# Reordering the first stage of a hybrid mLSTM, Fourier and pooling backbone: loads, spills, gates and V

### What is the reference?

```python
D_MODEL, SEQ, CTX_LEN, GRID_W = 1024, 1024, 256, 64      # float32 throughout
# layer 0 (even)
mod_x = silu(c) @ ada_w[0] + ada_b[0]                    # shift, scale, gate: 3 x 1024
mod_c = silu(c_ctx) @ ada_w[0] + ada_b[0]
hx = rmsnorm(x, norm_g[0]) * (1 + scale_x) + shift_x     # 1024 tokens
hc = rmsnorm(ctx, norm_g[0]) * (1 + scale_c) + shift_c   # 256 tokens
p = h @ win                                              # q, k, v, o, z_a, u_b, z_b, 16 gate columns
q, k = silu(short_conv(p[..., :2 * D_A]))                # conv of width 3 over tokens; 4 heads of 256
h = mlstm_bidir(q, k, v, gates)                          # context first, then the 1024 tokens
y_a = rmsnorm(sigmoid(o) * h) * head_g * silu(z_a)
y_b = fourier_mix(u_b) * silu(z_b)                       # fft2 over tokens and group channels, then fw[g]
x = x + gate_x * (concat(y_a, y_b) @ wout)
# layer 1 (odd): multi-scale grid pooling, silu gate, wout; then the final rmsnorm
```

### Which lines change?

Modulation weights are loaded between the x tiles; `tr` stands ahead of `dft` for each tile, and the last `dft` is put off until the shift product. st1 has a buffer per tile, and seven of the eight spills are issued on ScalarE's queue; the loads of the gates and of the first tiles of K and V wait for the spills whose buffers they take. ScalarE writes h_hi straight from hx, with scale and bias. In the shared loop K's product stands ahead of that of the gates. The modulation columns of layer two (`mod2`) and the rest of the gate work come behind V of the first head. In the last head V stands ahead of K. The spilled st1 is loaded without waiting for hw_scratch, which is read later, and the spilled K and V of two heads are loaded back after the first weights of the query stage. g_rows and row_of get a place of their own, and `rows` is made inside the Fourier stage.

```diff
     for h in KV_ORDER:
-        t += [("k", 2 * h), ("k", 2 * h + 1), ("v", h, 0), ("v", h, 1)]
+        k, v = [("k", 2 * h), ("k", 2 * h + 1)], [("v", h, 0), ("v", h, 1)]
+        t += v + k if h == KV_ORDER[-1] else k + v
...
-            jobs_s += [("dft", i), ("tr", i)]
-        jobs_s += [("tr", NCX + i) for i in range(NCC)]
+            jobs_s += [("tr", i), ("dft", i)]
+        jobs_s[-1:] = [("tr", NCX + i) for i in range(NCC)] + [("dft", NCX - 1)]
...
+        def kv_jobs(pos):
+            if pos == 0:
+                return k + v + [("mod2", 0)]
             if pos == 1:
+                return k + [("cols", n) for n in range(3)] + v + [("trw", 0), ("trw", 1)]
+            if pos == 2:
+                return [k[0], ("trw", 2), k[1], ("trw", 3)] + v
+            return v + k
...
+        def spill(eng, i):
+            RT.read(eng, ("dft", i))
+            rows = st1_dram[:].rearrange("(q b) n -> b q n", b=FB)
+            for b2 in range(2):
+                eng.dma_start(rows[2 * i + b2, 0:2 * WIN_W, :], st1[i][b2 * 2 * WIN_W:(b2 + 1) * 2 * WIN_W, :]
+                              ).then_inc(st1_spilled[i], 16)
...
-            for i in range(2, NCX):
+            load_x(2)
+            for i in range(3, NCH):
+                load_ada(i - 3)
                 load_x(i)
...
-            for i, blocks in enumerate((0, 1, 1, 2, 2, 2, 2, 0)):
-                spill(i)
-                for n in range(blocks):
-                    load_ada(more + n)
-                more += blocks
-            for n in range(more, 2 * KB):
+            for n in range(KB, NB_ADA):
                 load_ada(n)
+            for i in range(2):
+                sp.wait_ge(st1_spilled[i], 32)
             load(("gates",))
+            for i in range(2, 4):
+                sp.wait_ge(st1_spilled[i], 32)
             load(("k", 2 * a))
+            for n in range(NB_ADA, 2 * KB):
+                load_ada(n)
+            spill(sp, NCX - 1)
             RA.wait(sp, ("shift",))
...
-            load(("k", 2 * d))
-            for i in range(2):
-                sp.wait_ge(hw_spilled[i], 16 * NWT)
-            for i in range(3):
-                sp.wait_ge(st1_spilled[i], 32 * len(range(i, NCX, 3)))
+            for i in range(5, NCX):
+                sp.wait_ge(st1_spilled[i], 32)
+            RA.wait(sp, ("trw", 1))
             for at_g in range(2):
                 load_spilled(at_g)
-            load(("k", 2 * d + 1))
             for half in range(2):
                 load(("v", d, half))
+            for m in range(2):
+                load(("k", 2 * d + m))
...
-            for i in range(2):
-                sp.dma_start(k_t[2 + i][:], kt_dram[i]).then_inc(kv_back, 16)
-                sp.dma_start(v_tok[2 + i][:], vt_dram[i]).then_inc(kv_back, 16)
             for i in range(RING):
                 load(TILES[TI[("q", 0)] + i])
...
                 if h == 0:
+                    for i in range(2):
+                        sp.dma_start(k_t[2 + i][:], kt_dram[i]).then_inc(kv_back, 16)
+                        sp.dma_start(v_tok[2 + i][:], vt_dram[i]).then_inc(kv_back, 16)
                     sp.wait_ge(pv_done, NCH)
...
                 squares(i + 2)
-                if i == 2:
+                if i % 2 == 0:
+                    turned(i)
+                if i:
+                    spill(act, i - 1)
+                if i == 1:
                     act.wait_ge(c_vec, 16)
...
             for k in range(KB):
-                act.wait_ge(ht_done, k + 1)
-                act.activation(h_hi[:, k, :], h_t[k % 2][:], ACT.Copy).then_inc(h_high, 1)
+                act.activation(h_hi[:, k, TC:TA], hx[:, k, TC:TA], ACT.Identity, scale=gain[:, 0, k:k + 1],
+                               bias=mod[:, SHIFT0, k:k + 1])
+                act.activation(h_hi[:, k, 0:TC], hx[:, k, 0:TC], ACT.Identity, scale=gain[:, 1, k:k + 1],
+                               bias=mod[:, SHIFT0C, k:k + 1]).then_inc(h_high, 1)
```

More of the change, by code:

```diff
@@ L79, in weight_tiles @@
     for h in KV_ORDER:
-        t += [("k", 2 * h), ("k", 2 * h + 1), ("v", h, 0), ("v", h, 1)]
-    t += [("wa", 0), ("wb", 0), ("w128",)]
-    for g in range(1, GROUPS):
+        k, v = [("k", 2 * h), ("k", 2 * h + 1)], [("v", h, 0), ("v", h, 1)]
+        t += v + k if h == KV_ORDER[-1] else k + v
+    for g in range(GROUPS):
         t += [("wa", g), ("wb", g)]
+        t += [("w128",)] if g == 1 else []
     t += [("zb", m) for m in range(KB)]
@@ L249, in program @@
             x_lo.append(r(f"x_lo{i}", [P, D], F32R))
-        st1 = [r(f"st1_{i}", [DFT_M, D]) for i in range(3)]
+        st1 = [at(f"st1_{i}", [DFT_M, D], F32, HR - (8 if i < 4 else 6) * size([P, D]) + i * size([P, D])) for i in range(5)]
+        st1 += [r(f"st1_{i}", [DFT_M, D]) for i in range(5, NCX)]
         tab2[0] = r("tab2_0", [P, P])
@@ L397, in program @@
         jobs_f += [("yb", GROUPS - 1)]
[L398 to L410, removed]
-            if pos == 1:
[L412 to L418, removed]
@@ L419, in program @@
-        jobs_a += jobs_f + [("rows",)]
+        FIRST, LAST = KV_ORDER[0], KV_ORDER[3]
+        ST2_AT = {("v", KV_ORDER[2], 2): (0,), ("kc", 2 * LAST): (4, 5)}
+        ST2_AT.update({("v", LAST, n): (1 + n,) for n in range(3)})
+        jobs_a = [("shift",), ("mods",), ("kx", 2 * FIRST), ("kc", 2 * FIRST), ("gx",), ("gc",)]
+        def kv_jobs(pos):
+            h = KV_ORDER[pos]
+            k, v = [("k", 2 * h + i) for i in range(2)], [("v", h, n) for n in range(3)]
+            if pos == 0:
+                return k + v + [("mod2", 0)]
+            if pos == 1:
+                return k + [("cols", n) for n in range(3)] + v + [("trw", 0), ("trw", 1)]
+            if pos == 2:
+                return [k[0], ("trw", 2), k[1], ("trw", 3)] + v
+            return v + k
@@ L420, in program @@
+        for pos in range(HEADS):
+            for job in kv_jobs(pos):
+                if job[0] != "k":
+                    jobs_a += [job]
+                elif job[1] != 2 * FIRST:
+                    jobs_a += [("kx", job[1]), ("kc", job[1])]
+                last = ("kc", job[1]) if job[0] == "k" else job
+                jobs_a += [("st2", G_ORDER[at_g]) for at_g in ST2_AT.get(last, ())]
+        jobs_a += jobs_f
         RA = Ring("pair", sem, [p[:] for p in ps], jobs_a)
@@ L511, in program @@
         std_done, hn_done, x_high, x_low = [sem(n) for n in ("std_done", "hn_done", "x_high", "x_low")]
-        st1_spilled = [sem(f"st1_spilled{i}") for i in range(3)]
+        st1_spilled = [sem(f"st1_spilled{i}") for i in range(NCX)]
         acc_done, mod_read = sem("acc_done"), sem("mod_read")
@@ L615, in load_ada @@
                              ).then_inc(ada_landed[n % NB_ADA], 16)
[L617 to L623, removed]
             def load_spilled(at_g):
@@ L710, in _ @@
             RA.wait(sp, ("st2", G_ORDER[-1]))
+            load_fw(0)
+            load(("wb", 1))
+            load_fw(1)
             load(("w128",))
[L712 to L717, removed]
+            for i in range(2):
+                sp.wait_ge(hw_spilled[i], 16 * NWT)
             for g in range(2, GROUPS):
@@ L721, in _ @@
                 load(("wb", g))
+                part = (hw_hi, hw_lo)[g - 2]
+                sp.dma_start(part.bitcast(F32), hw_dram[g - 2]).then_inc(hw_landed[g - 2], 16)
             for m in range(RING):
@@ L917, in _, with first_product @@
             pe.wait_ge(c_ident, 16)
-            for i in range(NCX + NCC):
[L919 to L931, removed]
+            def first_product(i):
+                pair = RT.take(pe, ("dft", i))
+                if i:
+                    pe.wait_ge(x_low, i)
+                else:
+                    pe.wait_ge(tab_lo, 1)
+                    pe.wait_ge(x_low_first, 1)
+                for half in range(2):
+                    c = slice(half * 512, half * 512 + 512)
+                    ins = three(pair[0:DFT_M, half, :], tab1[1][:, i, :], tab1[2][:, i, :], x_hi[i % 2][:, c],
+                                x_lo[i % 2][:, c], True, True)
+                ins.then_inc(RT.done, 1)
+            for i in range(NCX + NCC):
                 pair = RT.take(pe, ("tr", i))
@@ L938, in _ @@
                 ins.then_inc(RT.done, 1)
-                if i == 4:
+                if i == 2:
                     pe.wait_ge(silu_c, 1)
[L941 to L944, removed]
+                if i >= 2:
+                    ada_block(i - 2, ps[3])
+                if i < NCX - 1:
+                    first_product(i)
             def columns(dst, acc):
@@ L974, in second_step @@
             def second_step(job):
[L976 to L989, removed]
+                for at_g in ST2_AT.get(job, ()):
+                    g = G_ORDER[at_g]
+                    if at_g == 0:
+                        pe.wait_ge(tab_lo, 2)
+                    pair = RA.take(pe, ("st2", g))
+                    pe.wait_ge(v_low, at_g + 1)
+                    n = min(C4, WIN_W - C4 * g) * 2 * FB
```

(231 more changed lines are left out.)

214 lines of the change are left out of this document (64 added, 150 removed).

### What did one profiled run look like?

How to read it: one execution, slowest core, us unless ns; L and a number is a source line. 1 busy time by engine, 2 the same in 40 slices (tenths; PEclk the granted TensorE clock), 3 DMA queues, 4 the chain that set the end, 5 groups by cost and what they waited for, 6 DMA issues and landing times.

```text
span 986.1 us, 13491 instructions; the slowest of 8 cores (969.1 to 986.1 us)
## 1 busy us (share of the span) xinstructions
PE 854.1 (87%) x4970; PEld 729.3 (74%) x4970; DVE 451.2 (46%) x551; ACT 325.7 (33%) x487; POOL 293.2 (30%) x182
## 2 busy tenths in 40 slices
PE   3662596899997799986996999999999899989996
PEld 2320285898987789976895968778687589969973
DVE  4521685754116314243212425655755835778102
ACT  7511433112522212233442543616347222220001
POOL 3400220003043223303353381562833814500000
PEclk9795697799999979998998999999999999989998
DMA  7346304222192412055239302413514046898840
GB/s 248 123 161 201 108 1 128 65 89 105 68 200 71 106 64 73 23 179 188 87 99 332 122 22 65 150 44 108 171 59 174 23 168 189 262 357 301 298 171 22
DMA packets 44681, 133.68 MB, mean 136 GB/s; under 512 B 11768, under 2 KB 15608, under 8 KB 43336
## 3 DMA queue, kind: packets, MB, share of 16 engines
q1 hardware_dynamic: 36296, 129.54, 39.8%
q10 hardware_dynamic: 8320, 3.28, 2.1%
HBM read 119.24 MB, written 13.57 MB: 135 GB/s over the span
## 4 chain that ended last, share of the span: by engine, by line
PE 65%; DMA 11%; DVE 9%; SPq 5%; DVEq 3%; issue 3%; ACT 3%; POOL 1%; ACTq 1%; POOLq 0%
PE ps L871 15%; PE ps L872 14%; PE ps L873 14%; PE ps L1269 6%; PE ps L1178 3%; DMA ada<-in_ada_w 3%; SPq L614 3%; PE ps L1299 3%; DVE acc L1702 3%; DMA ada_buf<-in_ada_w 2%; DMA hw_scratch<-wt_lo 2%; DMA w_raw<-in_tiles 2%; PE ps L1185 2%; SPq L622 2%; PE ps L1282 1%
## 5 line engine op out<-in xcount | busy, mean ns | idle before, releaser
L497 POOL TENSOR_TENSOR w_lo<-w_raw,w_hi 128x1024 fp32r<-128x1024 f32 x70 | 175.9, 2517 | 354.3 <-ACT w_hi L1324 350.7
L871 PE MATMUL ps<-w_hi,h_hi 128*128 128x256 f32 x320 | 92.9, 290 | 5.1 <-POOL w_lo L497 5.1
L871 PE MATMUL ps<-hw,w_hi 128*128 128x368 f32 (+1 forms) x256 | 88.3, 345 | 9.4 <-POOL w_lo L497 9.4
L871 PE MATMUL ps<-h_hi,w_hi 128*128 128x512 f32 (+1 forms) x216 | 79.9, 370 | 16.2 <-DVE h_lo L1799 8.7
L872 PE MATMUL ps<-w_lo,h_hi 128*128 128x256 f32 x320 | 92.3, 288 | 0.0
L873 PE MATMUL ps<-w_hi,h_lo 128*128 128x256 f32 x320 | 92.2, 288 | 0.0
L1324 ACT ACTIVATE w_hi<-w_raw 128x1024 fp32r<-128x1024 f32 x70 | 72.8, 1053 | 49.0 <-DMA w_raw<-in_tiles 48.9
L872 PE MATMUL ps<-hw,w_hi 128*128 128x368 f32 (+1 forms) x256 | 87.0, 340 | 0.0
L873 PE MATMUL ps<-hw,w_lo 128*128 128x368 f32 (+1 forms) x256 | 87.0, 340 | 0.0
L1178 PE MATMUL ps<-p_buf,v_tok 128*128 128x368 f32 (+7 forms) x320 | 74.5, 378 | 6.1 <-DVEq L2129 5.6
L872 PE MATMUL ps<-h_lo,w_hi 128*128 128x512 f32 (+1 forms) x216 | 79.2, 367 | 0.0
(11 more groups left out here) (301 smaller groups left out, 1724.9 us busy)
## 6 DMA issues: line engine op xcount, KB each, us to landing
w_raw<-in_tiles SPq DMA_DIRECT2D x74, 512.0 KB, 4.2
w_two<-in_tiles SPq DMA_DIRECT2D x28, 1024.0 KB, 5.8
ada<-in_ada_w SPq DMA_DIRECT2D x32, 512.0 KB, 4.7
ada_buf<-in_ada_w SPq DMA_DIRECT2D x16, 512.0 KB, 17.2
x_raw<-in_x_tok SPq DMA_DIRECT2D x8, 512.0 KB, 11.9
hw<-hw_scratch SPq DMA_DIRECT2D x2, 1600.0 KB, 11.8
st_scratch<-st SPq DMA_DIRECT2D x16, 184.0 KB
kt_scratch<-k_t SPq DMA_DIRECT2D x2, 1280.0 KB, 8.9
```

Of the source, the lines that this page charges most:

```text
L497: return eng.tensor_tensor(w_lo[s][:], w_raw[s][:], w_hi[s][:].bitcast(F32), ALU.subtract).then_inc(w_low, 1)
L871: pe.matmul(dst, ah, bh, start=start, stop=False)
```

### How fast was the old version?

| | before |
|---|---|
| median of 3 runs (lowest to highest) | 986.08 us (985.55 to 988.9) |
| profiled execution, its own time | 987.69 us |
| span of the profiled core (core 6) | 986.1 us |
| spans of the eight cores | 969.1 to 986.1 us |
| TensorE busy | 854.1 us (87%) |
| VectorE / ScalarE / GpSimd busy | 451.2 / 325.7 / 293.2 us |
| DMA over the span | 133.68 MB, mean 136 GB/s |

### What did the forecast say?

TensorE, busy 87%, was taken to bound the whole kernel, but SyncE's queue starved it early. Gains of 24 us to the first product and 26 us behind it, 50 us, less about 4 us, gave 940 us, range 920 to 966 us.

### What happened to the run time?

The kernel now needs 5.6% less time.

| | before | after |
|---|---|---|
| median | 986.62 us (985.55 to 988.9, 4 runs) | 933.39 us (928.73 to 1004.64, 4 runs) |
| profiled execution, span | 986.1 us, core 6 | 934.9 us, core 2 |
| TensorE busy | 854.1 us (87%) | 862.5 us (92%) |

The ratio is 0.9442, with a 95% interval of 0.9386 to 0.9498: 5.6% faster. The run of 1004.64 us was disturbed (four cores at a lower clock); such runs stay in the medians and ranges here and are left out of every ratio. The forecast was 940 us, between 920 and 966 us.

The account below looks back on a forecast made before the run.

Parts of the forecast that it names:

- SyncE's queue bounds the first stage: Up to 97 us the chain lies on SyncE's queue; spills and loads let the last modulation weight land only at 97.1 us.
- ScalarE inherits 33 us of issuing and becomes the pace: First stage: seven spill pairs at 4.7 us, 33 us, beside ScalarE's 41 us busy up to 100 us, set the pace.
- The first product at 98 us: End of the first stage: first product at 98 us instead of 122 us, 24 us gained.
- Moving the spills to the other queue matters: First stage: seven spill pairs leave SyncE's queue, so the modulation weights no longer wait for the transforms; part of 24 us.
- Waits for the gate slots: Behind the first product: TensorE's waits for PSUM slots (7.5 us) and layer two's modulation columns (3.5 us) shrink; 9 us gained.
- K and V back after the first q weights: 7 us: Query stage: heads' K and V return after the q weights are loaded; 7 of 14.5 us waiting on w_lo gained.
- The spilled stage no longer waits for the windows: 10 us: Spilled first stage stops waiting for hw_scratch behind head 0's windows; of v_lo 7.8 and w_hi 8.3 us, 10 gained.
- 4 us given back: Moved work and new waits (splits of h, TensorE's clock, head 1's K behind its V) cost about 4 us.

### Why was the prediction right in its sum and wrong about the pace of the first stage?

The main cause of the measured 5.6%, and its largest single part, is that the first product starts at 98.5 us instead of 121.8 us, 23.3 us of the 51.2 us between the two profiled spans: in the kernel before, the modulation weights stood in one queue behind DMAs that use two of the 16 DMA engines. These are the 16 spills, the DMAs that store the first transform's result (st1) to DRAM, 46 rows each; while one runs alone, the trace shows 53 GB/s and 0.13 of the engines, so each takes some 3.6 us. Cutting each spill into 32 and 14 rows, in the kernel before and with nothing else changed, took it from 990.6 to 950.8 us in one round (4.0%). The change leaves the spills slow and gets the weights around them. The other 28 us come from several later waits of TensorE, for work that now stands behind other work. With layer two's modulation columns alone put back in their old place the kernel was 20 us slower, with the spilled K and V loaded back at the old place 11 us; the 20 us are not all a gain over the kernel before, which waited 3.5 us there.

- **SyncE's queue bounds the first stage.** Right. In the kernel before the last modulation weights landed at 97.1 us; with the spills cut and the order kept they landed at 58 us, and the first product came 39 us earlier.
- **ScalarE inherits 33 us of issuing and becomes the pace.** Wrong; this is the step that failed. The 3.5 to 3.75 us per spill were taken for the price of issuing an instruction. They are the time in which two DMA engines move 184 KB, seen as a queue that backs up. ScalarE did stand still for 17 us at its queue, but with the spills cut, and twice as many issues, that fell to 4 us, the first product came at 78 us and the kernel took 916.5 us (7.5% less than the kernel before). What ended last in the measured kernel was the landing of spills: until 66 us SyncE waited for those of the first four tiles, to load weight tiles over their buffers, and only then asked for the last six modulation blocks, which stand behind these loads and landed at 88 us. No run put the six blocks ahead of the two waiting loads, and none separates SyncE's wait from ScalarE's stall, so what each costs stays open; the slow spills cause both.
- **The first product at 98 us.** It came at 98.5 us, but the agreement is luck: two errors of 10 us cancelled. The sum of ScalarE's busy time and issues had the stage at 78 us where the last weights had landed at 97 us; they landed at 88 us. From there to the first product the forecast left 20 us, and it took 10.5 us, as most of the blocks had been split and multiplied while the others landed. The spills alone don't give 66 us either: eight of them at 3.6 us are 29 us from 18 us on. Up to 39 us they moved only 0.45 MB, 2.4 spills, beside loads that kept 0.90 of the engines busy.
- **Moving the spills to the other queue matters.** Right in direction. With them back on SyncE's queue the kernel was 1.5%, 14 us, slower, and the first product came 18.5 us later. The Trainium skill ("DMA: Bandwidth & Descriptors", section "Issuing engines are not separate DMA queues") says that all DMAs run on the same 16 engines and interleave, whoever issues them. The trace agrees: spills alone move 52 to 53 GB/s on either queue, and on ScalarE's queue they were slowed by the loads of SyncE's. What was gained is that loads no longer stand behind them.
- **Waits for the gate slots (the PSUM that VectorE's gate work holds) and for layer two's modulation columns: 9 us.** Right mechanism, too small. From the first product to the second head's first K copy the profiled cores gained another 16.7 us (225.6 to 185.6 us, less 23.3 us). Beside the 11 us of waits, the granted clock was 0.80 from 150 to 200 us before, and 1.00 and then 0.84 after. With only those columns put back ahead of V, the kernel was 20 us slower: TensorE waited 17.8 to 21.9 us. No run undid the part of the gate slots alone.
- **K and V back after the first q weights: 7 us.** Right mechanism; with those four loads put back, the kernel took 943.2 us, 1.1% or 11 us more, with one wait of 8.9 us.
- **The spilled stage no longer waits for the windows: 10 us.** TensorE's waits for a weight tile's high part (w_hi) and for the low part of the spilled stage (v_lo) fell on the profiled core from 8.3 and 7.8 us to 3.9 and 0.8 us. But v_lo still holds six of the other cores for 4.3 to 7.9 us, so that on the eight cores the two waits together shrank by 6 to 13 us. No run undid this part alone.
- **4 us given back.** A longer wait for u_lo (the low part of an operand of the Fourier groups; 7.6 us where it was 2.4 us) is 5 us of it. In the profiled execution two cores also ran at 0.81 from 200 to 300 us, at 1.00 before, and their mean clocks were 0.922 and 0.930. That execution took 936.5 us; two others, in which no core's mean clock was below 0.949, took 928.7 and 930.3 us. So this clock comes and goes between executions of the same kernel, and no run shows that the change caused it.

The sum was 46 us, against 53 us measured by the medians and 55 us by the ratio. The two terms that were too small, by 4 and 8 us, are more than that difference; the longer wait and the lower clock stand against them.

### What carries over to other kernels?

A queue instruction that takes 3.5 us beside others of 0.35 us isn't dear to issue; look at the DMA share and GB/s of a stretch in which only that transfer runs. If the share times 16 is a small number, count the rows: a 46-row transfer ran on two engines, and cutting it into 32 and 14 rows was worth 4% of the old kernel and 1.9% more on top of the change. And when a stage is made to start earlier, ask what the next stage will wait for then: layer two's columns cost 3.5 us in the old kernel and 20 us in the same place in the new one.

### What did the runs show of the hardware that was not expected?

- A DMA of 46 rows of 4 KB moved 52 to 53 GB/s, with 0.13 of the engines busy; loads of 128 rows brought the stretch to 351 GB/s.
- Beside loads such DMAs slow down: 2.4 of them moved in 21 us on ScalarE's queue while loads on SyncE's kept 0.90 of the engines busy.
- A queue backs up behind such DMAs: the instruction after the second one waited 3.5 us on SyncE's queue, and one pair held ScalarE for 10.3 us.
- A full load queued behind two such spills landed only after 10.7 us, with few or no other loads under way (82 GB/s from 46 to 57 us), where the median load of weights over the whole kernel landed in 4.2 us. This was in the kernel after with its loads in the old order, the modulation blocks behind the spills: TensorE's new order waits for a block in every round, and the first product came at 143 us, against 122 us before the change (the ratio was 0.987, and 0.944 with the new order of loads).
